# An encoder block on one core: the first expert choice in four parts instead of two, and 24 projection tiles and 14 groups of gathers in one written order

## The diff under test

The choice of block 0 is made in four parts of two heads instead of two parts of four; blocks 1 to 3 keep two parts. The scratch tables of `choose` are laid out by head, and the one-hot table and the expert indices' copy are bfloat16 instead of float32, in all blocks. `FIRST_ORDER` now holds, after the choice's second part, the third and fourth parts, the 24 late tiles with their copies and 14 groups of gathers in one order, then block 1's attention begins; before, 4 groups stood in the choice, and a loop over the 8 pieces with one group for each followed it. Fourteen groups instead of 12 are so done ahead of block 1's attention, and `USED` has 18 places instead of 20. Pieces 2, 3 and 4 of the late weights are loaded into a free part of `proj` as soon as the keys are transposed, long before block 0's choice. GpSimd no longer waits for the whole query projection ahead of its first gather, but for the buffer of each gather.

```diff
@@ -71,6 +71,7 @@
 DVE_STEPS = 210
+FIRST_DVE_STEPS = 254
 FIN_STEPS = 5
...
-USED = "-xxxxxxxxxxx--x-x--xx-x-x-x-x-x-"
+USED = "-xxxx-xxxxxx--x-xxxxx---x---x---"
 BATCHES = SLOTS // BATCH
...
@@ -108,22 +109,31 @@
                + [x for u in range(A_STEPS) for x in ([f"attend{u}"] + ([f"gate_tile{u}"] if u < G_CH else [])
                                                       + ([f"gate_copy{u - 1}"] if 0 < u <= G_CH else []))]
                + ["subln", "y_tiles", "y_copy", "sigmoid", "branches", "merge", "m_tiles", "m_copy", "outproj",
-                  "ln1_rows", "ln1", "h_tiles", "h_copy", "query0", "qq_copy0", "keys0", "query1", "s_copy0", "qq_copy1", "keys1",
-                  "query2", "s_copy1", "top0", "qq_copy2", "keys2", "query3", "top1", "cand0", "best0", "s_copy2",
-                  "qq_copy3", "keys3", "s_copy3", "begin", "chooseA0", "exp0", "chooseB0", "chooseC0", "top2", "E",
-                  "top3", "cand1", "E", "best1", "E", "chooseA1", "exp1", "chooseB1", "E", "chooseC1"])
-EARLY = 2 * FIRST_ORDER.count("E")
+                  "ln1_rows", "ln1", "h_tiles", "h_copy", "query0", "qq_copy0", "keys0", "query1", "s_copy0", "top0",
+                  "qq_copy1", "keys1", "cand0", "best0", "query2", "s_copy1", "chooseA0", "exp0", "chooseB0",
+                  "chooseC0", "qq_copy2", "keys2", "top1", "cand1", "best1", "query3", "s_copy2", "qq_copy3", "keys3",
+                  "s_copy3", "chooseA1", "exp1", "chooseB1", "chooseC1", "begin", "early_tile0", "E0", "early_copy0",
+                  "top2", "early_tile1", "E0", "early_copy1", "cand2", "best2", "early_tile2", "E1", "early_copy2",
+                  "chooseA2", "exp2", "chooseB2", "early_tile3", "early_tile4", "E0", "early_copy3", "early_copy4",
+                  "chooseC2", "early_tile5", "E0", "early_copy5", "top3", "early_tile6", "E1", "early_copy6",
+                  "cand3", "best3", "early_tile7", "early_tile8", "E1", "early_copy7", "early_copy8", "chooseA3",
+                  "exp3", "chooseB3", "early_tile9", "E0", "early_copy9", "chooseC3", "early_tile10", "early_tile11",
+                  "E2", "early_copy10", "early_copy11", "early_tile12", "early_tile13", "early_tile14", "E3",
+                  "early_copy12", "early_copy13", "early_copy14", "rope1", "early_tile15", "early_tile16", "E3",
+                  "early_copy15", "early_copy16", "early_tile17", "early_tile18", "E2", "early_copy17",
+                  "early_copy18", "early_tile19", "early_tile20", "E3", "early_copy19", "early_copy20",
+                  "early_tile21", "early_tile22", "early_tile23", "E3", "early_copy21", "early_copy22",
+                  "early_copy23"])
+
+
+DONE = 2 * sum(name[0] == "E" for name in FIRST_ORDER)
 LATE_PIECES = 8
 LOOP_CH = LATE_PIECES
-ROPE_PIECE = 6
-
-
 ATTENTION_PLACES, FIRST_TAKE = 13, (1, 2, 3, 3)
-LATE_BY_DVE, LAST_BY_DVE = 3, 2
-EARLY_BY_DVE = 0
+LAST_BY_DVE = 2
 DIAGS_BY_ACT = (0, 1)
...
+        def late_home(p):
+
+            if 2 <= p <= 4:
+                c = (p - 1) * COLS + QA + D
+                return proj[:, c:c + 2048]
+            return wbuf[:, p % 2, :]
...
-        cand = [work[:, (2 + n) * 1024:(2 + n) * 1024 + HEADS // 2 * CANDS].rearrange("p (h n) -> p h n", h=HEADS // 2)
-                for n in range(2)]
-        eq = [W(n).rearrange("p (k a) -> p k a", a=TOPK) for n in range(2)]
-
-        def small(n, i, width=SLOTS // 2):
-            return work[:, (2 + n) * 1024 + i * (SLOTS // 2):(2 + n) * 1024 + i * (SLOTS // 2) + width]
+
+        def heads_of(b, n):
+            return (2 * n, 2) if b == 0 else (4 * n, 4)
+
+        def parts(b):
+            return 4 if b == 0 else 2
+
+        def all_parts(b):
+            return sum(parts(c) for c in range(b))
+
+        def cand_of(h0, nh):
+            at = (2 + h0 // 4) * 1024 + h0 % 4 * 256
+            return work[:, at:at + nh * CANDS].rearrange("p (h n) -> p h n", h=nh)
+
+
+        def eq_of(h0, nh):
+            at = h0 // 4 * 1024 + h0 % 4 * 256
+            return work[:, at:at + nh * 128].bitcast(BF16).rearrange("p (k a) -> p k a", a=TOPK)
+
+        def small(h0, nh, i):
+            at = (2 + h0 // 4) * 1024 + h0 % 4 * 256 + i * nh * TOPK
...
         tiles_by_dve = sem("tiles_by_dve")
         xT_late_landed = sem("xT_late_landed")
-        late_landed = [sem("late_landed0"), sem("late_landed1")]
...
+                if name == "rope1":
+                    stage("rope", 1)
+                    continue
+                if name[0] != "E":
                     stage(name, 0)
                     continue
                 for half in range(2):
-                    batch(n + half, EARLY_BY_DVE)
+                    batch(n + half, int(name[1:]))
                 n += 2
...
+            def load_late(p):
+                sp.dma_start(late_home(p), win_d[(KV_CH + p) * P:(KV_CH + p + 1) * P, :]).then_inc(late_landed[p], 16)
+
             sp.sem_inc(out_stored, 16)
             for n in range(OUT_W, QUERY_W + 4):
                 sp.wait_ge(*tile_ready(PIECES[min(NCH - WI_BUFS + n - OUT_W, NCH - 1)], 0))
                 load_first(n)
+            sp.wait_ge(kT_ready, 5)
+            for p in (2, 3, 4):
+                load_late(p)
             sp.wait_ge(y_tiles_ready, 1)
             sp.dma_start(xblk, x_d[ds(0, P), :]).then_inc(x_landed, 16)
...
@@ -595,14 +635,12 @@
                          xT_d[1:NB].rearrange("b p c -> p b c")).then_inc(xT_late_landed, 16)
             load_sub_keys(0, 2)
             load_sub_keys(0, 3)
-            for j in range(2):
-
-                sp.wait_ge(query_ready, 5 + j)
-                sp.dma_start(wbuf[:, j, :], win_d[(KV_CH + j) * P:(KV_CH + j + 1) * P, :]).then_inc(late_landed[j], 16)
-            for p in range(2, QG_CH):
-                sp.wait_ge(late_tiles_ready, (p - 1) * LATE)
-                sp.dma_start(wbuf[:, p % 2, :], win_d[(p + KV_CH) * P:(p + KV_CH + 1) * P, :]
-                             ).then_inc(late_landed[p % 2], 16)
+            for p, used in ((0, 5), (1, 6)):
+                sp.wait_ge(query_ready, used)
+                load_late(p)
+            for p, done in [(6, 1), (5, 2)] + [(p, p - 1) for p in range(7, QG_CH)]:
+                sp.wait_ge(late_tiles_ready, done * LATE)
+                load_late(p)
...
             nc.gpsimd.memset(zeros[:], 0.0).then_inc(constants_set, 1)
-            pool.wait_ge(query_ready, 8)
-
             for c in range(NB):
-                for half in range(2):
-                    pool.wait_ge(chosen, 2 * c + half + 1)
+                for part in range(parts(c)):
+                    h0, nh = heads_of(c, part)
+                    pool.wait_ge(chosen, all_parts(c) + part + 1)
                     pool.sem_inc(waits_passed, 1)
-                    for i in range(half * SLOTS // 2, (half + 1) * SLOTS // 2):
+                    for i in range(h0 * TOPK, (h0 + nh) * TOPK):
                         n = c * SLOTS + i
...
@@ -637,6 +674,13 @@
                         elif n >= RING:
                             pool.wait_ge(slot_free[slot_no[n]], use_no[n])
                             pool.sem_inc(waits_passed, 1)
+                        elif ("slot", slot_no[n]) in FIRST_HOME:
+
+                            m = max(m for m in range(N_W) if FIRST_HOME[m] == ("slot", slot_no[n]))
+                            if m >= QUERY_W:
+                                pool.wait_ge(query_ready, m - QUERY_W + 1)
+                            else:
+                                pool.wait_ge(outproj_ready, 4)
                         nc.gpsimd.indirect_dma_start(
...
-                tail, row, wide = [small(n, i) for i in (8, 9, 10)]
-                sif = small(n, 6, SLOTS).rearrange("p (h i k) -> p h i k", h=4, i=2)
+                h0, nh = heads_of(b, n)
+                hs, cols, size = slice(h0, h0 + nh), slice(h0 * TOPK, (h0 + nh) * TOPK), nh * TOPK
+                pa, pb = small(h0, nh, 0).bitcast(U32), small(h0, nh, 1).bitcast(U32)
+                paf, pbf, e1, e2 = [small(h0, nh, i) for i in (2, 3, 4, 5)]
+                tail, row, wide = [small(h0, nh, i) for i in (8, 9, 10)]
+                sif = small(h0, nh, 6).bitcast(BF16).rearrange("p (h i k) -> p h i k", h=nh, i=2)
+                eq = eq_of(h0, nh)
...
-                steps.alone(v.tensor_tensor(eq[n], pf.unsqueeze(2).to_broadcast([P, half, TOPK]),
-                                            iota16[:].unsqueeze(1).to_broadcast([P, half, TOPK]), ALU.is_equal))
-                eq4 = eq[n].rearrange("p (h k) a -> p h k a", h=4)
-                steps.alone(v.tensor_tensor(eq4, eq4, sif[:, :, i, :].unsqueeze(2).to_broadcast([P, 4, TOPK, TOPK]),
+                steps.alone(v.tensor_tensor(eq, pf.unsqueeze(2).to_broadcast([P, size, TOPK]),
+                                            iota16[:].unsqueeze(1).to_broadcast([P, size, TOPK]), ALU.is_equal))
+                eq4 = eq.rearrange("p (h k) a -> p h k a", h=nh)
```

(111 more changed lines are left out.)

3 lines of the change are left out of this document (1 added, 2 removed).

## The computation

```python
proj = x @ w_in                                   # 1024 x 4352: q, k, v of A and B, and the gates
ya = gqa_attention(qa, ka, va)                    # 8 heads of 64, 512 keys
yb = diff_attention(qb, kb, vb, lam, subln_b, lambda_init)
gates = jax.nn.sigmoid(gate_logits + b_gate).reshape(B, S, 2, D)
merged = gates[:, :, 0, :] * (ya @ w_proj_a) + gates[:, :, 1, :] * (yb @ w_proj_b)
h = layer_norm(DN_ALPHA * x + merged @ w_out, ln1_g, ln1_b)

def peer_ffn(h, w_query, sub_keys, u_table, v_table):
    q = (hf @ w_query).reshape(T, 8, 2, 128)      # 8 heads, two halves
    s = jnp.einsum('thid,hind->thin', q, sub_keys)
    sv, si = lax.top_k(s, 16)                     # 16 of 128, for each head and half
    cand = (sv[:, :, 0, :, None] + sv[:, :, 1, None, :]).reshape(T, 8, 256)
    cv, ci = lax.top_k(cand, 16)                  # 16 of 256 pairs, for each head
    i1 = jnp.take_along_axis(si[:, :, 0, :], ci // 16, axis=-1)
    i2 = jnp.take_along_axis(si[:, :, 1, :], ci % 16, axis=-1)
    experts = i1 * 128 + i2
    gates = jax.nn.softmax(cv, axis=-1)
    ...
        a = jnp.einsum('td,thkd->thk', hb, jnp.take(u_table, eb, axis=0))
        w = jax.nn.gelu(a, approximate=False) * gb
        return jnp.einsum('thk,thkd->td', w, jnp.take(v_table, eb, axis=0))

out = layer_norm(DN_ALPHA * h + y, ln2_g, ln2_b)
```

## Baseline

| | before |
|---|---|
| median time | 1789.32 us |
| profiled execution: its time, its span | 1790.02, 1788.2 us |
| granted TensorE clock, share of full speed | 0.88 |
| DVE busy, PE busy | 1319.7, 1355.9 us |
| DMA traffic | 649.65 MB, mean 363 GB/s |
| of it the gathers (software queue) | 536.90 MB, 512 gathers |
| DMA rate, 270 to 380 us and from 1200 us on | 419 to 424 GB/s |
| DMA rate, 200 to 250 us | 1 to 220 GB/s, in 10 and 20 us stretches |
| block 0's four score groups come from TensorE at | 219.3, 228.3, 237.4, 246.4 us |
| VectorE, `top` of one score group (4 rows) | 5.9 us busy (23.5 us for the four) |
| VectorE, `best` of 4 heads | 4.7 us busy (9.5 us for two) |

### Profiler output for the unedited kernel

How to read it: one execution, slowest core, us unless ns; L and a number is a source line. 1 busy time by engine, 2 the same in 40 slices (tenths; PEclk the granted TensorE clock), 3 DMA queues, 4 the chain that set the end, 5 groups by cost and what they waited for, 6 DMA issues and landing times.

```text
span 1788.2 us, 15589 instructions
## 1 busy us (share of the span) xinstructions
PE 1355.9 (76%) x4828; PEld 795.7 (44%) x4828; DVE 1319.7 (74%) x3007; ACT 389.0 (22%) x897; POOL 591.9 (33%) x518
## 2 busy tenths in 40 slices
PE   8998857988998776498788675888677776655554
PEld 7865653865664652144376232344464321111111
DVE  2514279778777388968767897889668979888887
ACT  0133121113432121355111222544101220000000
POOL 0000023324333133343343443435324446544440
PEclk9999988989999888698899987899889888777777
DMA  7544349989899977899999999999999999999995
GB/s 275 235 141 163 117 187 423 421 348 394 346 373 406 386 308 294 360 406 378 419 418 419 420 418 420 393 398 402 416 417 421 422 421 422 421 422 422 421 421 235
DMA packets 98979, 649.65 MB, mean 363 GB/s; under 512 B 10448, under 2 KB 11984, under 8 KB 23248
## 3 DMA queue, kind: packets, MB, share of 16 engines
q0 software_dynamic: 73728, 536.90, 73.3%
q1 hardware_dynamic: 25168, 111.76, 15.9%
HBM read 646.52 MB, written 2.10 MB: 363 GB/s over the span
## 4 chain that ended last, share of the span: by engine, by line
PE 39%; DVE 29%; DMA 24%; issue 4%; ACT 3%; POOL 1%; DVEq 0%; SPq 0%; POOLq 0%; ACTq 0%
DMA ring<-in_uv,idx 13%; PE psum L1409 11%; DVE ring L951 11%; PE psum L1219 9%; DMA proj<-in_w_chunks 6%; PE psum L1370 5%; PE psum L1204 4%; DVE y_dve L973 3%; DMA proj<-in_uv,idx 3%; DMA wbuf<-in_w_chunks 2%; PE psum L1275 2%; DVE proj L951 2%; PE psum L1337 2%; PE psum L1349 1%; PE psum L1304 1%
## 5 line engine op out<-in xcount | busy, mean ns | idle before, releaser
L640 POOL DMA_INDIRECT ring<-in_uv,idx x439 | 504.4, 1149 | 1051.8 <-PE psum L1409 676.7
L1409 PE MATMUL psum<-ring,proj 128*128 128x512 f32 x1108 | 595.6, 685 | 245.2 <-DVE proj L968 132.4
L951 DVE CUSTOM_DVE_ANT_0 ring<-ring,h 128x1024 f32<-128x1024 f32 x439 | 521.8, 1222 | 70.1 <-DMA ring<-in_uv,idx 66.3
L1409 PEld LDWEIGHTS psum<-ring,proj 128*128 128x128 f32 x1108 | 227.1, 215 | 575.8 <-issue 239.1
L1136 ACT ACTIVATE gelu<-dots 128x2 f32<-128x2 f32 x256 | 51.4, 203 | 824.2 <-DVE dots L951 823.8
L973 DVE SCALAR_TENSOR_TENSOR y_dve<-ring,wts,y_dve 128x1024 f32<-128x1024 f32 x162 | 207.4, 1280 | 2.0
L1409 PE MATMUL psum<-proj 128*128 128x512 f32 x172 | 102.4, 727 | 58.7 <-DVE proj L968 48.2
L1219 PE MATMUL psum<-wbuf,proj 128*128 128x256 f32 x576 | 131.3, 383 | 0.0
L640 POOL DMA_INDIRECT proj<-in_uv,idx x73 | 87.1, 1193 | 108.4 <-PE psum L1409 88.1
L1219 PEld LDWEIGHTS psum<-wbuf,proj 128*128 128x128 f32 x576 | 108.9, 192 | 20.7 <-issue 5.6
L773 DVE TENSOR_REDUCE negmax<-psum 128x1 f32<-128x512 f32 x64 | 42.7, 688 | 90.3 <-PE psum L1275 89.9
(11 more groups left out here) (175 smaller groups left out, 1398.7 us busy)
## 6 DMA issues: line engine op xcount, KB each, us to landing
wbuf<-in_w_chunks SPq DMA_DIRECT2D x28, 1024.0 KB, 20.1
proj<-in_w_chunks SPq DMA_DIRECT2D x26, 1024.0 KB, 18.6
ring<-in_w_in SPq DMA_DIRECT2D x17, 1024.0 KB, 9.9
wbuf<-in_w_in SPq DMA_DIRECT2D x12, 1024.0 KB, 9.1
ring<-in_w_chunks SPq DMA_DIRECT2D x10, 1024.0 KB, 5.0
ring<-in_uv,idx POOLq DMA_INDIRECT x439, 14.5
work<-in_w_chunks SPq DMA_DIRECT2D x16, 256.0 KB, 16.1
ring<-in_xT SPq DMA_DIRECT2D x4, 512.0 KB, 6.8
```

The source lines that it names most:

```text
L640: nc.gpsimd.indirect_dma_start(out=slot(n), out_offset=None, in_=uv_d, in_offset=bass.IndirectOffsetOnAxis(ap=idx[c % 2][:, i:i + 1], axis ...
L951: ins = v.tensor_tensor_reduce(out=u, in0=u, in1=h[B // BATCHES % 2][:], scale=1.0, scalar=0.0, op0=ALU.mult, op1=ALU.add, accum_out=dots[ ...
L1409: ins = t_.matmul(bank[j][:], diag_of(n), slot(n)[:, D + j * 512:D + (j + 1) * 512], start=False, stop=False, skip_group_check=True)
```

## A guess before measuring

The prediction took transfers to bind from the first gather on. Attention 18 us sooner and three groups of about 5 us, against 5 us of small instructions and a longer weight queue, were counted as 16 us gained: 1773 us, range 1756 to 1792.

## On the chip

The kernel now needs 1.4% less time.

The changed kernel takes 1763.49 us (median of four runs, 1762.52 to 1764.08) against 1789.69 us for the kernel before in the same comparison. The ratio is 0.9857 with a 95% interval of 0.9843 to 0.9871: 26.2 us, or 1.4%, faster. The profiled execution took 1763.61 us and its span is 1761.8 us.

What follows compares the result with a forecast made beforehand.

Steps and rivals of the forecast that it cites:

- From the first gather on the transfers bind: Whole kernel from the first gather: DMA engines run at 423 GB/s with gathers in flight, so transfers set the time.
- The first gather at about 239 us, 12 us earlier: Block 0's choice: gathers need two heads' choice, 18 us after the copy, so begin near 239 instead of 251.4 us.
- Block 1's attention at about 415 us, 18 us sooner: Start of block 1's attention: about 415 instead of 433.7 us, with 56 gathers worked off instead of 48.
- 74 MB: Ahead of block 1's attention: 56 and 10 more gathers and 5 pieces, taking DMA 176 us from 239.
- its terms for VectorE: VectorE from 220 us: about 66 us for choice, 68 for 56 dots, 24 for sums, some 25 for the rest.
- Over the chain 16 us gained: Whole kernel: net gain counted after all gains and costs, 16 us, giving 1773 us.
- the queue for weights: Weight loads: a longer queue, named as a cost against the gains, with no size given.
- Block 1's choice loses three groups of about 5 us: Block 1's choice, VectorE busy 18 of 20 us and DMA share 0.63: three groups of about 5 us fewer.
- Some 44 more small VectorE instructions, 5 us: VectorE: some 44 more small instructions, a cost of 5 us against the gains.
- The strongest way to slower, engines that wait for each other in one written order: VectorE, ScalarE, TensorE wait between tiles and groups; ring stays full; block 1's attention starts at 445, for 1798 us.

## Review

### Why the prediction was right in direction and range, and short in size

The main cause of the measured 26.2 us is that transfers were moved out of the stretch in which they set the pace, into the one ahead of the first gather, in which the DMA engines were nearly idle. With the early first gather and the early load of three weight pieces both undone, and all else left as changed, the kernel took 1782.8 us instead of 1763.5: these two are 19.3 us of the gain. By 251.4 us the changed kernel had moved 51.5 MB and the kernel before 44.0, which at 421.5 GB/s is 17.8 us. The rest, some 7 to 9 us, is DMA time that is lost less often on the way to the end of block 1's stage. It comes from the regrouped gathers and the narrower tables together: with these two undone as well the kernel took 1794.2 us, 11.4 more. Against it stand some 6 us that the remaining part, four parts of the choice in one written order, costs. The three together are 24.7 of the 26.2 us.

What the prediction said, point by point:

- *From the first gather on the transfers bind.* Right in the main. The rate is 418 to 422 GB/s in every full slice behind 1190 us, and 3.1 MB of weights put back among the gathers cost 8.5 us (6.4 by the ratios to the kernel before) where 3.1 MB over 421.5 GB/s is 7.5. It does not hold throughout: between 440 and 840 us slices of 44 us are at 309 to 420 GB/s, and in block 1's choice the mean is 326. The Trainium skill, page "DMA: Bandwidth & Descriptors", section "Specifications", gives 435 GB/s as the ceiling of the fabric; the measured 418 to 422 GB/s fit under it. The same table names about 358 GB/s as the limit of HBM for a core; by the page's section "Bandwidth" that is what each core gets when both of a pair stream. Here one core is at work, and the measured rate is above it.
- *The first gather at about 239 us, 12 us earlier.* Right: it was issued at 237.1 us, 14.3 us earlier. With the first gather alone held back to 251.2 us the kernel took 1775.3 us, so 11.8 us of the head start reach the end (9.7 by the ratios).
- *Block 1's attention at about 415 us, 18 us sooner.* This is the step that failed. It began at 427.5 us, 6.1 us sooner. What was mis-sized is the two more groups that are worked off ahead of it. With these two groups taken out again, and block 1's other groups at their old places, attention began at 415.1 us, so they cost 12.4 us of the 18. The prediction let 74 MB pass at full rate from 239 us on, 176 us; measured from the first gather at 237.1 us to the start of attention are 76.6 MB, 181.6 us at 421.5 GB/s, and 8.8 us more of lost DMA time. TensorE stood 10.9 us just ahead of attention, for a gather of the last group. The other count did not support the date either: its terms for VectorE, 66 + 68 + 24 + 25 us from 220 us on, end at 403 and not at 415 us. VectorE was busy 176 us from there to the start of attention, so its work was not the term that was short. One visible stop is not the cause: VectorE stood 6.1 us in block 1's rotary stage, waiting for a square root of ScalarE, and the DMA rate fell to 313 GB/s between 360 and 380 us. But it stood 5.9 us there in the kernel before and 5.8 us in the variant that begins attention at 415.1 us. With the three pieces loaded late it stood only 1.2 us, and attention began at 434.8 us.
- *Over the chain 16 us gained.* Too little, by 10 us, and not derived: the terms that are named are 18 us for attention, three groups of 5 us and minus 5 us for small instructions, which is 28, and the queue for weights that should take off the rest has no size. The sum mixed dates of events with bytes. The three pieces that are loaded early entered the date of attention but had no price of their own at the end. They are worth 8.5 us there: without them, and all else as changed, the kernel took 1772.0 us. The head start and the pieces and nothing else, 12 + 7.5 us, would have given 1770 us. That the direction and the range held although the date of attention failed owes something to luck: the date was too early by 12.5 us and the sum too small by 10.
- *Block 1's choice loses three groups of about 5 us.* Right as a reading of that stage: from the first query product to the end of the stage it took 98.9 instead of 112.6 us. With the two groups and all places of before put back, and nothing else, the kernel took 1766.8 us against 1763.5, with overlapping intervals, although attention then began 12.4 us earlier. So, with the early start and the early loads in place, moving work across block 1's attention brought little that these runs can tell from nothing. With both of them gone, the groups and the tables together were worth 11.4 us, and no run parts the two.
- *Some 44 more small VectorE instructions, 5 us.* VectorE has 47 instructions more, and its busy time fell by 2.2 us. The product on the one-hot table got shorter with bfloat16, which the sum had left out: with float32 put back VectorE was busy 1323.8 us, 4.1 more than before the change, so the 5 us themselves were about right. That kernel took 1766.8 us, which is not clearly apart from 1763.5.
- *The strongest way to slower, engines that wait for each other in one written order.* Such waits are there (6.1 us of VectorE and 10.9 us of TensorE above), but attention began at 427.5 and not at 445 us. With the other four parts of the change undone, four choice parts in the one order were indeed slightly slower than the kernel before, by 0.2 to 0.5%. The rest covered that cost.

What stays open: which part of the order costs the 6 us in that last kernel, and how the 11.4 us of groups and tables are shared between the two. Undone alone, each took 3.3 us (4.5 and 2.9 by the ratios), each within its interval of nothing.

### What to carry to other kernels

Where transfers set the pace from some moment on, count bytes: whatever is moved before that moment, into a stretch where the DMA engines idle, comes off the end at about the plateau rate, and here two such prepayments added (11.8 and 8.5 us alone, 19.3 together). The date of an event in the middle is no measure of progress if the work done by then differs: one variant started block 1's attention 12.4 us earlier and ended no sooner. A part that seems worth nothing when it alone is undone can still be worth something: two parts at 3.3 us each, within the noise, were worth 11.4 us together once the prepayments were gone. Before a wait is blamed, look for it in the kernel before: the 6.1 us wait of the changed kernel was 5.9 us there. Price every load that a change moves out of the busy stretch, also when it is a side line of the diff.

### What the runs showed of the hardware

bfloat16 shortened only one of the three instructions that handle the one-hot table. VectorE's groups by form in the kernel after, 1000 to 1060 us (busy us, mean ns):
```profile
L974 DVE TENSOR_TENSOR work<-work,iota 128x1024 bf16<-128x1024 f32 x3 | 3.7, 1226 | 0.1
L979 DVE TENSOR_REDUCE work<-work 128x64 f32<-128x1024 bf16 x3 | 3.7, 1220 | 0.1
L977 DVE TENSOR_TENSOR work<-work 128x1024 bf16<-128x1024 bf16 x3 | 2.1, 692 | 0.1
```
The comparison that reads float32 and writes bfloat16 takes 1226 ns, and the reduction that reads bfloat16 takes 1220, as both did in float32 (1225 and 1219 to 1220 ns). The product of two bfloat16 operands takes 692 ns instead of 1225. The Trainium skill, page "VectorE: DVE Perf Modes", section "The perf-mode tier table (the rule you actually need)", lets a two-operand instruction run at twice the rate in bfloat16 and a reduction never; this trace agrees, with a factor of 1.8 at 1024 elements.

The square root in block 1's rotary stage that stopped VectorE for 6.1 us costs 0.21 us itself. ScalarE's timeline in the kernel after, around it:
```profile
354.99 0.38 ACT L1127 ACTIVATE proj<-psum 128x256 f32<-128x256 f32 x1 [3.48 <-PE psum L1261]
358.85 0.38 ACT L1127 ACTIVATE proj<-psum 128x256 f32<-128x256 f32 x1 [3.48 <-PE psum L1261]
359.26 1.28 ACT L1089 ACT_TABLE_LOAD   x1
360.55 0.21 ACT L1089 ACTIVATE root<-ss 128x8 f32<-128x8 f32 x1
360.78 1.28 ACT L1186 ACT_TABLE_LOAD   x1
```
VectorE had asked for it at 354.7 us (its tensor_scalar started at 354.49 and took 0.17). ScalarE's own order put two tile copies first, each 3.5 us of waiting for TensorE, and the function table load of 1.28 us came on top. The second load, at the line of the gelu, comes behind the root and is not part of VectorE's wait.
